# Keys turned in place and the prompt's softmax one turn later, router logits beside the output product, and a GpSimd sum of squares

**Profile.** One profiled execution on the slowest core, in us unless ns is written; L12 is line 12 of the kernel. 1 busy time (PEld: TensorE's weight loads), 2 busy tenths in 40 slices (PEclk: granted clock), 3 DMA queues, 4 the chain that ended last, 5 costly groups with the idle time before them and its releaser, 6 DMA issues. The chain is left out here.

```text
span 1666.0 us, 33341 instructions
## 1 busy us (share of the span) xinstructions
PE 1411.2 (85%) x13819; PEld 943.8 (57%) x13819; DVE 619.8 (37%) x1466; ACT 366.7 (22%) x954; POOL 111.7 (7%) x187
## 2 busy tenths in 40 slices
PE   5999878788889587777748999999889769999995
PEld 3434545456556455544536766666567546676674
DVE  3225167766511310100125778877810401111112
ACT  1011244544421100000003333443310110100011
POOL 0001102322210100000020000000000000000001
PEclk9999968777879588898978999999889779999997
DMA  9367348987861589999992445555240769999983
GB/s 315 136 248 252 126 133 272 313 291 247 315 240 37 190 296 396 397 386 397 392 283 66 112 146 161 162 169 180 100 138 1 293 220 394 396 384 388 383 321 115
DMA packets 198631, 407.74 MB, mean 245 GB/s; under 512 B 14632, under 2 KB 101401, under 8 KB 198425
## 3 DMA queue, kind: packets, MB, share of 16 engines
q1 hardware_dynamic: 163760, 333.21, 55.2%
q0 software_dynamic: 14880, 48.98, 8.8%
q10 hardware_dynamic: 19836, 23.36, 4.7%
HBM read 363.86 MB, written 41.64 MB: 243 GB/s over the span
## 5 line engine op out<-in xcount | busy, mean ns | idle before, releaser
L1453 PE MATMUL four<-ring,arena 128*32 128x256 f32 x4096 | 260.7, 410 | 67.3 <-issue 65.7
L1453 PEld LDWEIGHTS four<-ring,arena 128*32 128x32 f32 x4096 | 167.2, 118 | 152.1 <-issue 100.3
L1984 PE MATMUL four<-xnT,ring 128*128 128x320 f32 x768 | 215.9, 435 | 0.0
L1984 PEld LDWEIGHTS four<-xnT,ring 128*128 128x128 f32 x768 | 142.5, 190 | 62.0 <-issue 8.0
L1473 PE MATMUL bank<-ring,arena 128*32 128x256 f32 x2560 | 144.8, 380 | 5.1 <-issue 2.7
L1576 DVE TENSOR_TENSOR arena<-arena,four 128x128 f32<-128x128 f32 x64 | 18.5, 289 | 319.5 <-ACT arena L1519 319.5
L1473 PEld LDWEIGHTS bank<-ring,arena 128*32 128x32 f32 x2560 | 96.5, 110 | 43.4 <-issue 9.6
L1519 ACT ACTIVATE arena<-four 128x128 f32<-128x128 f32 x64 | 17.8, 278 | 333.6 <-PE four L1453 333.6
L766 DVE STREAM_TRANSPOSE ring<-ring 128x1024 f32<-128x1024 f32 x64 | 76.3, 1225 | 39.3 <-PE four L866 16.1
L808 POOL DMA_DIRECT2D ring<-in_cache_v x128 | 69.1, 540 | 223.0 <-issue 210.3
L343 PE MATMUL four<-ring,xnT 128*128 128x512 f32 x160 | 72.8, 611 | 0.0
(11 more groups left out here) (406 smaller groups left out, 1923.3 us busy)
## 6 DMA issues: line engine op xcount, KB each, us to landing
ring<-in_w_expert_down SPq DMA_DIRECT2D x32, 2048.0 KB, 12.8
ring<-in_w_expert_gate SPq DMA_DIRECT2D x32, 2048.0 KB, 13.6
ring<-in_w_expert_up SPq DMA_DIRECT2D x32, 2048.0 KB, 19.2
ring<-in_cache_k SPq DMA_DIRECT2D x128, 256.0 KB, 4.5
ring<-in_cache_v POOLq DMA_DIRECT2D x128, 256.0 KB, 5.8
ring<-in_w_in_even SPq DMA_DIRECT2D x9, 2048.0 KB, 15.9
ring<-in_w_in_odd SPq DMA_DIRECT2D x16, 1024.0 KB, 9.5
ring<-in_w_in_odd SPq DMA_DIRECT2D x16, 512.0 KB, 10.6
```

Of the source, the lines that this page charges most:

```text
L1453: mm = pe.matmul(bank[2 + s][pair_rows(p), 0:256].rearrange("p (q n) -> p q n", q=2), x_in[par][:, k, 32 * s:32 * s + 32], w[:, :, k, P * ...
L1984: mm = pe.matmul(bank[c % 3][:, 0:NT], w[:, k, P * (c % 4):P * (c % 4) + P], xnT[:, k, 0:NT], start=(k == 0), stop=(k == KC - 1))
```

**Old kernel.**

- median of 3 runs: 1675.9 us (1669.13 to 1676.91)
- profiled execution, its time / its span: 1667.68 us / 1666.0 us
- TensorE matmul busy: 1411.2 us (85%)
- VectorE busy: 619.8 us (37%)
- ScalarE busy: 366.7 us (22%)
- GpSimd busy: 111.7 us (7%)
- DMA: 407.74 MB, 245 GB/s over the span

**Reference program.**

```python
def even_mixer(xn, pos, ret_s0, moba_fn, w_in, w_out, q_g, k_g):
    ...
    ro, ret_state = scan_chunks(step, ret_s0.astype(F32), (rq, rk, rv), min(RET_CHUNK, t))
    ro = jax.nn.silu(rg.astype(F32)) * rmsnorm(ro).reshape(bsz, t, RET_HEADS * RET_DV)
    ...
    mo = moba_fn(mq, mk, mv).reshape(bsz, t, MOBA_HEADS * MOBA_HD)
    y = jnp.concatenate([ro.astype(xn.dtype), mo.astype(xn.dtype)], axis=-1) @ w_out
    return y, ret_state, mk, mv

def odd_mixer(xn, ...):
    ...
    yz = y.reshape(bsz, t, D_INNER) * jax.nn.silu(z.astype(F32))
    yz = rmsnorm(yz.reshape(bsz, t, SSM_GROUPS, D_INNER // SSM_GROUPS), norm_g.reshape(SSM_GROUPS, -1))
    return yz.reshape(bsz, t, D_INNER).astype(xn.dtype) @ w_out, new_buf, s_fin

def hier_moe(xn, w_rg, w_re, w_g, w_u, w_d):     # after each mixer, on rmsnorm(h, norm_ffn)
        lg = (t @ w_rg).astype(F32)               # 4 groups
        pg = jax.nn.softmax(lg, axis=-1)
        gi = jnp.argmax(lg, axis=-1)
        wg = jnp.take_along_axis(pg, gi[:, None], axis=-1)
        le = (t @ w_re).astype(F32).reshape(-1, MOE_GROUPS, MOE_EXPERTS_PER_GROUP)
        le = jnp.take_along_axis(le, gi[:, None, None], axis=1)[:, 0]
        pe = jax.nn.softmax(le, axis=-1)
        top_p, top_i = lax.top_k(pe, MOE_TOPK)    # 2 of the group's 4 experts
        ...
        h = jax.nn.silu(jnp.einsum('nd,edf->nef', t, w_g)) * jnp.einsum('nd,edf->nef', t, w_u)
        h = h * gate[..., None].astype(h.dtype)
        return jnp.einsum('nef,efd->nd', h, w_d)
```

**Change tried.** Five things are changed. The keys lie in three half-sample blocks, are transposed where they lie, and the next sample's first half is loaded and may be turned before the scores of the sample before it are done; its second half is loaded when they are done. The prompt head's mask, softmax and transposes move into the following turn, with a PSUM bank of their own. The router product runs on rows that are scaled by the norm's gain only, chunk by chunk beside the output product; the norm's root is taken for each token afterwards, as part of the exponentials and of the copies of the token rows. Picking one of equal maxima takes one multiplication by an order, one maximum and one comparison instead of a chain, the slots are worked out ahead of the probabilities, and the running counts take 4 matmuls instead of 9. In the state-space groups GpSimd adds the two halves of the squares, so that one matmul sums them instead of two. The core of the diff:

```diff
+        def gained(dve, own, l, c):
+            own.settle()
+            own.step_to(dve.tensor_scalar(xnT[:, c, 0:NT], hT[:, c, :], g_ffn[:, l, c:c + 1], None, ALU.mult),
+                        sem("xn_ready"), XN_BEFORE[1 + 2 * l] + c + 1)
+        def route_rows_act(act, own, l):
+            k = 1 + 2 * l
+            own(act.activation(part(16592, 1), eps[:, :], ACT.Sqrt))
+            for i, (c, cols, n) in enumerate(NORM_PARTS[k]):
+                act.wait_ge(sem("h_ready"), H_BEFORE[k] + i + 1)
+                own.step_to(act.activation(sq[:, c, cols], hT[:, c, cols], ACT.Square), sem("norm_sq"), SQ_BEFORE[k] + i + 1)
+            act.wait_ge(sem("norm_sum"), k)
...
+        def route_part_pe(pe, l, c):
+            norm_part_pe(pe, 1 + 2 * l, c)
+            if c == 0:
+                pe.wait_ge(sem("wr_loaded"), 64)
+            pe.wait_ge(sem("xn_ready"), XN_BEFORE[1 + 2 * l] + c + 1)
+            mm = pe.matmul(bank[6][0:20, 0:NT], wr[:, l, c, :], xnT[:, c, 0:NT], start=(c == 0), stop=(c == KC - 1))
+            if c == KC - 1:
+                mm.then_inc(sem("routed"), 1)
...
             def turn(self, h):
                 pe = self.pe
                 pe.wait_ge(sem("pm_probs"), h + 1)
-                pe.wait_ge(sem("ret_root"), h + 1)
                 for i in range(3):
-                    mm = pe.transpose(bank[4][:, P * i:P * i + P], pm_s[:, P * i:P * i + P], ident[:, :])
+                    mm = pe.transpose(bank[6][:, P * i:P * i + P], pm_s[:, P * i:P * i + P], ident[:, :])
                 mm.then_inc(sem("pm_T"), 1)
             def outputs(self, h):
                 pe, mv = self.pe, q_tok["mv"]
                 pe.wait_ge(sem("pm_T_taken"), h + 1)
-                pe.wait_ge(sem("ret_out"), h + 1)
-                o, v = bank[5], slice(HD * h, HD * h + HD)
+                o, v = bank[6], slice(HD * h, HD * h + HD)
                 pe.matmul(o[rows(h), 0:2 * P], mv[:, 0, v], pm_T[:, 0:2 * P], start=True, stop=False)
                 pe.matmul(o[rows(h), P:2 * P], mv[:, 1, v], pm_T[:, 2 * P:3 * P], start=False, stop=True)\
...
         v_quarter = [ring[:, i // 2, 2048 * (i % 2):2048 * (i % 2) + 2048].rearrange("p (k n) -> p k n", k=4) for i in range(4)]
-        kT = ring[:, 4:6, :].rearrange("p s n -> p (s n)")
-        kT_of = kT.rearrange("p (g c i) -> p g c i", g=N_PAGES, c=16)
+        K_BLOCKS = 3
+        k_blocks = ring[:, 3:3 + K_BLOCKS, :]
+        k_pages = k_blocks.rearrange("p s (g c i) -> p s g c i", g=8, c=16)
+        def half_block(b, half):
+            return (2 * b + half) % K_BLOCKS
+        def key_unit(b, u):
+            at = 1024 * (u % 4)
+            return k_blocks[:, half_block(b, u // 4), at:at + 1024]
+        def unit_loaded(u):
+            return ("k0_loaded", 128) if u < 4 else (f"k{u - 3}_loaded", 32)
         probs = part(0, 2, PAST_LEN, of=ring[:, 2, :])
-        W_OUT_SLOTS = (3, 4, 5)
...
-            i = UNITS * b + u
-            dve.wait_ge(sem(f"k{u % 4}_loaded"), 32 * (i // 4 + 1))
-            wait_pos(dve, "s_done", b)
-            dve.transpose(kT[:, 1024 * u:1024 * u + 1024], k_unit[u % 4]).then_inc(sem("kt_turned"), 1)
+            name, n = unit_loaded(u)
+            dve.wait_ge(sem(name), n * (b + 1))
+            dve.transpose(key_unit(b, u), key_unit(b, u)).then_inc(sem("kt_turned"), 1)
...
+            def load(b, *units):
+                for u in units:
+                    name, n = unit_loaded(u)
+                    page_loads(sp, "cache_k", key_unit(b, u).rearrange("p (k n) -> p k n", k=2), 2 * (UNITS * b + u), name)
+            sp.wait_ge(sem("proj_done"), 10)
+            load(0, 0, 1, 2, 3)
+            sp.wait_ge(sem("proj_done"), 13)
+            load(0, 4, 5, 6, 7)
+            sp.wait_ge(sem("turned"), 4)
+            load_state(sp, 0)
+            sp.wait_ge(sem("proj_done"), 18)
+            sp.wait_ge(sem("kt_turned"), 4)
+            load(1, 0, 1, 2, 3)
+            for b in range(DEC_BATCH):
+                sp.wait_ge(sem("s_done"), b + 1)
+                if b + 1 < DEC_BATCH:
+                    load(b + 1, 4, 5, 6, 7)
+                if b + 2 < DEC_BATCH:
+                    sp.wait_ge(sem("kt_turned"), UNITS * (b + 1) + 4)
+                    load(b + 2, 0, 1, 2, 3)
+                if b % 2 == 1 and b + 1 < DEC_BATCH:
+                    store_state(sp, b // 2)
+                    load_state(sp, b // 2 + 1)
             w_out_sp(sp)
...
                 last = b > 0
                 ret.scores(b)
-                ret.states(b, 0)
                 scores(b)
                 if last:
-                    prompt.outputs(b - 1)
+                    prompt.turn(b - 1)
                 ret.outputs(b)
                 if last:
+                    prompt.outputs(b - 1)
                     turn_probs(b - 1, 0)
-                ret.states(b, 1)
+                ret.states(b, 0)
+                ret.sums(b)
                 if last:
                     values(b - 1, 0)
                     turn_probs(b - 1, 1)
-                ret.sums(b)
-                prompt.scores(b)
+                ret.states(b, 1)
                 if last:
                     values(b - 1, 1)
-                prompt.turn(b)
                 if b + 1 < DEC_BATCH:
                     own_scores(b + 1)
                 if last:
                     turn_outputs(b - 1)
-            prompt.outputs(HEADS - 1)
+                prompt.scores(b)
             turn_probs(DEC_BATCH - 1, 0)
+            prompt.turn(HEADS - 1)
             values(DEC_BATCH - 1, 0)
             turn_probs(DEC_BATCH - 1, 1)
+            prompt.outputs(HEADS - 1)
             values(DEC_BATCH - 1, 1)
             turn_outputs(DEC_BATCH - 1)
...
                 last = b > 0
                 if last:
-                    pm_take_outputs(act, own, b - 1)
-                scores(b)
+                    pm_exps(act, own, b - 1)
+                scores(b, 0)
+                if last:
+                    pm_take_turned(act, own, b - 1)
+                scores(b, 1)
                 ret_squares(act, own, b)
                 if last:
+                    pm_take_outputs(act, own, b - 1)
                     take_probs(b - 1, 0)
                 ret_root(act, own, b)
                 if last:
                     take_probs(b - 1, 1)
                 if b + 1 < DEC_BATCH:
                     windows(b + 1)
-                pm_exps(act, own, b)
-                pm_take_turned(act, own, b)
                 for part in range(2):
                     exps(b, part)
+            pm_exps(act, own, HEADS - 1)
+            take_probs(DEC_BATCH - 1, 0)
+            pm_take_turned(act, own, HEADS - 1)
+            take_probs(DEC_BATCH - 1, 1)
             pm_take_outputs(act, own, HEADS - 1)
-            for part in range(2):
-                take_probs(DEC_BATCH - 1, part)
             act.wait_ge(sem("st_stored"), 64)
...
                 ret.scale(b)
                 if last:
+                    prompt.mask(b - 1)
                     ret.out(b - 1)
                 keys(b + 1, 0, 1)
+                if last:
+                    prompt.probs(b - 1)
+                keys(b + 1, 2, 3)
+                maxima(b, 0)
                 ret.update(b, 0)
-                maxima(b, 0)
-                keys(b + 1, 2)
                 maxima(b, 1)
                 ret.update(b, 1)
                 if b + 1 < HEADS:
                     ret.spread(b + 1)
                 offsets(b)
-                keys(b + 1, 3, 4)
-                prompt.mask(b)
-                keys(b + 1, 5, 6)
-                prompt.probs(b)
-                if last:
-                    normalise(b - 1)
-                keys(b + 1, 7)
+                keys(b + 1, 4, 5, 6, 7)
                 if b + 1 < DEC_BATCH:
                     own_mask(b + 1)
                 if last:
+                    normalise(b - 1)
                     outputs(b - 1)
+            prompt.mask(HEADS - 1)
+            prompt.probs(HEADS - 1)
             ret.out(HEADS - 1)
             normalise(DEC_BATCH - 1)
...
             for c in range(KC):
                 dve.wait_ge(sem("even_out"), c + 1)
                 own.step_to(dve.tensor_tensor(hT[:, c, :], hT[:, c, :], bank[c % 4][:, 0:NT], ALU.add), sem("h_ready"), KC + c + 1)
+                gained(dve, own, 0, c)
             own.settle()
...
+            pe.wait_ge(sem("route_step"), route_step(l, ROWS))
+            for t in range(3):
+                mm = pe.transpose(bank[0][:, 33 * t:33 * t + 33], route_rows[:, P * t:P * t + P], ident[0:33, 0:33])
             mm.then_inc(sem("routed"), 1)
+            for i in range(4):
+                piece(i)
+            pe.wait_ge(sem("route_step"), route_step(l, CHOSEN))
+            pe.matmul(bank[1][:, 0:64], earlier[:, :], chosen_4.rearrange("p t e -> p (t e)"), start=True, stop=False)
+            for u in range(3):
+                mm = pe.matmul(bank[1][:, 16 * u + 16:64].rearrange("p (t e) -> p t e", e=16), ones[:, :],
```

(130 more changed lines are left out.)

87 lines of the change are left out of this document (36 added, 51 removed).

**Forecast.** Each stretch was bound differently: router by waiting and serial VectorE steps, attention by the prompt's wait with DMA nearly full. Router 35, less 5 for matmuls, plus attention 18, about 48 us less: 1628 us, range 1600 to 1652 us.

**Outcome.** Slower: a run takes 0.62% more time than it did.

The changed kernel took 1682.8 us (median of 14 runs, 1677.71 to 1694.97) against 1674.71 us before (14 runs). The ratio is 1.0062, with a 95% interval from 1.0043 to 1.0082: slower by 0.6%, where 1628 us was forecast. The profiled execution took 1679.07 us, 11.2 us of span more than the one before.

The account below looks back on a forecast made before the run.

Parts of the forecast that it names:

- Removing the prompt's wait of 26.5 us gives 18 us in the attention: Attention turns: the later turn removes the wait for the prompt's probabilities, 2 to 2.5 us a turn, 18 us in all.
- DMA leaves little room in a turn: Attention turns of about 31 us: DMA at 0.87 has little room left, so only 2 to 2.5 us a turn.
- The strongest way to not faster: Attention: late second key halves, turns 4 us longer; router gain lost to contention; 1677 us; same 0.04, slower 0.03.
- The router's slots stand 17 to 18 us earlier in each layer: Last residual chunk to slots: norm and product leave this path, 30.5 us falls to about 12 us in each layer.
- the estimate of what stays: Router path: last norm and matmul 1.5, copies and transposes 1.5, 24 VectorE steps at 0.2, counting 1.5, slots 1.5; about 12 us.
- That gain carries to the end, 35 us: Router into experts, both layers: an earlier first expert frees weight slots earlier, so all 35 us should reach the end.
- this contention: Layer 1 scatters share the engines with the weights; in the 1677 us case this takes back the router's gain.
- Sixteen router matmuls cost about 5 us: Output products: sixteen more router matmuls, about 5 us set against the gain.
- The sum of squares saves 2 us at most: State-space groups: the sum of squares saves 8 matmuls, 2 us at most.

**Why the prediction was wrong.**

**The main cause.** The change made two chains of waits through the attention turn long, each of which leads from a turn's first step to the next turn's, and each about 37 us, where the turn had been 32.3 us; they closed the loop side by side, so the turns ran at 37.2 us and the kernel at 1682.8 us. With the attention of before and the rest of the change it took 1657.1 us. Moving the last four key transposes forward alone gave 1689.65 us, asking for the decay matrix earlier alone gave 1678.49 us, and both together gave 1653.87 us with turns of 32.0 us. With either edit alone, the chain that was left held the turns at 37.5 us (four turns in the middle with the transposes moved, whose six turns average 35.4 us; the mean of all six with the matrix earlier).

**The first chain runs through GpSimd's queue.** The value products of the sample before free the value buffers; GpSimd then issues eight value pages, one every 1.15 us, and behind them the decay matrix (281.63 to 290.17 us in one turn), which lands 3.2 to 6.2 us later. The retention's scaling, the product of a head's scores with that matrix and the first step of VectorE's turn, needs it. In three of the changed kernel's six turns the scaling (L608) began about 0.1 us after the matrix (L675) had landed, as here, where it landed 6.2 us after its request:

```profile
328.30 0.54 POOL L675 DMA_DIRECT2D arena<-in_c_dmat  x1
...
334.61 0.56 DVE L608 TENSOR_TENSOR arena<-bank,arena 128x384 f32<-128x384 f32 x1 [3.66 <-issue]
```

In the other three, turn about with these, the matrix had landed 1.2 to 1.7 us before, and the scaling began as the second chain ended (at 295.62 us in the turn told first). With the transposes moved alone the matrix held all six turns, with the matrix earlier alone it held none. The kernel before had the first chain too; from its timeline, the scaling (L577), the value products (L906), the first value page (L808) and the decay matrix (L644):

```profile
300.76 0.56 DVE L577 TENSOR_TENSOR arena<-bank,arena 128x384 f32<-128x384 f32 x1 [2.78 <-issue]
...
312.43 1.08 PE L906 MATMUL bank<-ring,xnT 128*32 128x128 f32 x32
...
314.75 0.54 POOL L808 DMA_DIRECT2D ring<-in_cache_v  x1 [10.50 <-PE bank L906]
...
324.61 0.54 POOL L644 DMA_DIRECT2D arena<-in_c_dmat  x1
```

There the value products followed the scaling by 11.7 us, because the prompt's chain came later in TensorE's queue. The change put it in between, and the same arc took 19.4 us (259.04 to 278.45 us). In the kernel before, too, the scaling stood for 13.0 us in four of the six turns until the matrix landed; what the earlier request would give with the attention of before was not tried.

**The second chain runs through VectorE's queue.** Prompt transposes and prompt output now use PSUM bank 6, which the retention's state products use as well, so it is not a bank of their own as the change was meant to give them; the state products therefore moved behind the prompt's output. The second state update ran at 283.81 us, the offsets behind it, four key transposes of 4.62 us behind those, and only then the normalising for which TensorE stood 6.88 us, until 293.12 us. The next head's scores stand behind that in TensorE's queue, and the scaling at 295.62 us began as they ended, which closes this chain. Both chains begin with the scaling and the prompt's probabilities.

**Step by step.**

- *Removing the prompt's wait of 26.5 us gives 18 us in the attention.* This step failed. It took the sum of one wait as time that can be removed, without asking what else closes the turn. In the changed kernel the same transposes still cost 22.5 us of TensorE's idle time, and a new wait of 44.3 us, for the normalised output of the sample before, came beside them. The attention ended 19.7 us later in the trace, and by the runs its part of the change cost about 25 us (1682.8 against 1657.1 us). Even with both chains cut a turn was 32.0 us, against 32.6 us with the attention of before, and TensorE still idled 34 us at these two places in six turns.
- *DMA leaves little room in a turn.* That was not what held the turns. DMA's share went down with the longer turns, from 0.79 to 0.77, and stood at 0.81 with turns of 32.0 us.
- *The strongest way to not faster: late keys, each turn 4 us longer.* The size was near, 4.9 us a turn; the mechanism was not, so that its 1677 us came near the measured time is luck. VectorE waited 0.3 us for keys in the six turns.
- *The router's slots stand 17 to 18 us earlier in each layer.* About right: 30.5 became 10.9 us in layer 0 (19.6 us earlier), and 29.2 became 12.1 us in layer 1 (17.1 us earlier). (The terms of the estimate of what stays add up to 10.8 us, not to about 12.)
- *That gain carries to the end, 35 us.* Mis-sized: 16.2 us reached the first expert in layer 0 and only 3.9 us in layer 1. There the scatter of the token rows and their way back took 26.0 us instead of 14.0 us. The stretches of layer 1 from the last residual chunk to the scatter, the scatter's issue, and from there to the first expert, changed kernel first, then the one before:

```profile
1315.70:1329.30 13.60, 9.19 (x43) 5.73 (x41) 7.29 (x40) 5.98 (x10) 0.02 (x1) 0.73 0.94 359
1329.30:1336.50 7.20, 0.00 (x0) 0.00 (x0) 3.15 (x17) 0.81 (x3) 5.67 (x6) 0.50 1.01 381
1336.50:1355.30 18.80, 0.01 (x1) 0.04 (x1) 0.00 (x0) 0.00 (x0) 0.00 (x1) 0.50 1.03 399
```

```profile
1301.40:1330.90 29.50, 19.58 (x94) 17.04 (x92) 16.32 (x68) 6.00 (x11) 0.00 (x0) 0.64 0.98 387
1330.90:1338.20 7.30, 0.00 (x0) 0.00 (x0) 1.24 (x6) 0.00 (x0) 5.72 (x6) 0.50 1.01 399
1338.20:1344.90 6.70, 0.00 (x0) 0.00 (x0) 0.00 (x0) 0.00 (x0) 0.00 (x0) 0.50 0.72 237
```

The output product leaves six weight slots late, so the earlier scatter runs among the weight loads: DMA is full (share 1.03, 399 GB/s) for the 18.8 us behind the last scatter, where it had drained to 0.72 in the 6.7 us before. The prediction named this contention and took nothing off for it; it cost 12 us. The Trainium skill states in "DMA: Bandwidth & Descriptors", section "Issuing engines are not separate DMA queues", that transfers started by the scalar, sync or GpSimd engine run on the same 16 DMA engines and interleave. This trace agrees, with the 26.0 us against 14.0 us. In the changed kernel DMA is full or nearly so (0.94, 1.01 and 1.03) from the last residual chunk to the first expert, so a still shorter router would hardly bring the first expert of layer 1 forward; that, and that the scatter alone would be quick again without the loads, was not tried.

- *Sixteen router matmuls cost about 5 us.* It was 10 us, 5.0 us in each output product: each chunk takes two overlapping passes of 440 ns, 0.72 us together, though they have only 20 output rows; the passes of the output product itself, with 128, take 433 ns in layer 1. Seven of the eight chunks lie in the output product, the last behind it.
- *The sum of squares saves 2 us at most.* Mis-sized: the stage of the groups was 3.3 us shorter between the two traces, 329.9 against 333.3 us, and it lasted 329.8 to 330.0 us in all seven traces with the change. No run isolates the edit.

Router and squares together were worth 17 us (1657.1 us with the attention of before, 1673.67 us for the kernel before beside it), about half of the 32 us that were forecast for them (35 less 5, and 2).

**What to carry to other kernels.**

A wait in a loop is worth what the turn falls to when it is gone, and that is the next closed chain: before moving work between turns, follow each chain once around, through every in-order queue, the DMA-issuing ones too. A small load that the next turn begins with doesn't belong behind bulk loads that wait for buffers. If one edit that clears a visible wait doesn't shorten the time, look for a second loop of nearly the same length and cut both before the theory is dropped.

**What the runs showed of the hardware.**

- GpSimd issued value pages of 256 KB at one every 1.15 us (0.54 us busy and 0.61 us between), so that the 224 KB load behind eight of them started 8.5 us after the first (281.63 to 290.17 us).
- A matmul pass with 20 output rows and 320 columns in float32 took as long (440 ns) as one with 128 output rows (433 ns), both at a granted clock of 1.00.
- Six scatters that were issued into a full weight stream were followed by the read of their rows 11.7 us after the last issue ended, with DMA still at 1.03, against 3.4 us in the kernel before, where DMA was down to 0.72 (1336.50 to 1348.15 us, 1338.15 to 1341.52 us).
